# The state buffer of a bidirectional scan stored chunk-major instead of group-major

## What was changed

The buffer becomes X[r, k, l, g], with the 32 groups innermost, and the scan's small operands (`zz`, `q12`, `a8`) become [.., l, g]. A second view `Xe` names the same memory as [r, g, l, k] for the copies, whose order of elements stays as it was. In the scan, one operand had steps of 792 bytes (g) and 132 bytes (l) and now has 32 adjacent floats for each lane. In the copies, a run of 32 chunks had been adjacent and now has a step of 768 bytes. The number of instructions of scan and copies and the sizes of their tiles stay. One wait of VectorE on its own earlier instructions is added ahead of the first `xb`, and the host reads the final states in the new order.

```diff
@@ -117,9 +117,9 @@
         self.cc = sb("cc", [128, 8, 2], F32)
         self.sc = sb("sc", [128, 8, 2], BF16)
         self.mcol = sb("mcol", [128, 2, 2, 8, 2], F32)
-        self.zz = sb("zz", [128, 2, 32, 3], F32)
-        self.q12 = sb("q12", [128, 2, 2, 32, 3], F32)
-        self.a8 = sb("a8", [128, 2, 2, 32, 3], F32)
+        self.zz = sb("zz", [128, 2, 3, 32], F32)
+        self.q12 = sb("q12", [128, 2, 2, 3, 32], F32)
+        self.a8 = sb("a8", [128, 2, 2, 3, 32], F32)
         self.fo = [sb(f"fo{i}", [96, 128], F32) for i in range(2)]
         self.nmx = sb("nmx", [128, 4], F32)
         self.Z = sb("Z", [128, 2, 2, 12], F32)
@@ -157,8 +157,9 @@
         self.xin = [X[:, 12288 + i * 2048:14336 + i * 2048].bitcast(F32) for i in range(4)]
         self.uaA = X[:, 0:4096].rearrange("p (g s m) -> p g s m", s=8, m=16)
         self.uaB = X[0:64, 4096:8192].rearrange("p (g s m) -> p g s m", s=8, m=16)
-        self.Xp = X[:, 0:25344].bitcast(F32).rearrange("p (r g l k) -> p r g l k", r=2, g=32, l=6)
-        self.Xq = X[:, 0:25344].bitcast(F32).rearrange("p (r a k) -> p r a k", r=2, k=33)
+        self.Xp = X[:, 0:25344].bitcast(F32).rearrange("p (r k l g) -> p r k l g", r=2, k=33, l=6)
+        self.Xq = X[:, 0:25344].bitcast(F32).rearrange("p (r k a) -> p r k a", r=2, k=33)
+        self.Xe = X[:, 0:25344].bitcast(F32).rearrange("p (r k l g) -> p r g l k", r=2, k=33, l=6)
         self.za = [X[:, 22016 + i * 1536:23552 + i * 1536] for i in range(2)]
         self.tmp = [X[:, 16896 + i * 1024:17920 + i * 1024].bitcast(F32) for i in range(4)]
         self.Qt = [[X[:, (2 * i + m) * 1536:(2 * i + m + 1) * 1536] for m in range(2)] for i in range(2)]
@@ -478,7 +479,7 @@
                 i = 2 * ri + tr
                 b = 6 + i % 2
                 take(b)
-                e.transpose(K.bank(b)[0:96, 0:128], K.Xq[:, ri, 96 * tr:96 * tr + 96, 32], K.identf[:]).then_inc(*q.up("finT", h, i))
+                e.transpose(K.bank(b)[0:96, 0:128], K.Xq[:, ri, 32, 96 * tr:96 * tr + 96], K.identf[:]).then_inc(*q.up("finT", h, i))
                 frees[b] = [("fo", h, i)]
 
     def glu():
@@ -855,7 +856,7 @@
             for ri in range(2):
                 q.wait_ge("X", h, blk, pair, ri)
                 g0 = 4 * blk + 2 * pair
-                copy(K.Xq[0:64, ri, 6 * g0:6 * g0 + 12, 1:33], K.bank(2 * pair + ri)[0:64, 0:384].rearrange("q (a k) -> q a k", k=32),
+                copy(K.Xe[0:64, ri, g0:g0 + 2, :, 1:33], K.bank(2 * pair + ri)[0:64, 0:384].rearrange("q (g l k) -> q g l k", g=2, l=6),
                      "XF", h, blk, pair, ri)
 
     def tok(kind, n2, tt):
@@ -882,7 +883,7 @@
             q.wait_ge("YB", 0, 6 + blk)
         q.wait_ge("scan", h)
         for ri in range(2):
-            copy(K.Sb[blk % 2][0:64, ri].rearrange("q g (l k) -> q (g l) k", k=32), K.Xq[0:64, ri, 24 * blk:24 * blk + 24, 0:32], "SbF", h, blk)
+            copy(K.Sb6[blk % 2][0:64, ri], K.Xe[0:64, ri, 4 * blk:4 * blk + 4, :, 0:32], "SbF", h, blk)
 
     def gelu(h, blk):
         kt = 4 * h + blk // 2
@@ -1302,19 +1303,19 @@
                 q.wait_ge("X", h, blk, pair, ri)
                 g0 = 4 * blk + 2 * pair
                 p = K.bank(2 * pair + ri)[64:128, 0:384].rearrange("q (g l k) -> q g l k", g=2, l=6)
-                e.tensor_copy(out=K.Xp[64:128, ri, g0:g0 + 2, 0:2, 1:33], in_=p[:, :, 0:2, ::-1]).then_inc(*q.up())
-                e.tensor_copy(out=K.Xp[64:128, ri, g0:g0 + 2, 2:6, 1:33], in_=p[:, :, 5:1:-1, ::-1]).then_inc(*q.up("XB", h, blk, pair, ri))
+                e.tensor_copy(out=K.Xe[64:128, ri, g0:g0 + 2, 0:2, 1:33], in_=p[:, :, 0:2, ::-1]).then_inc(*q.up())
+                e.tensor_copy(out=K.Xe[64:128, ri, g0:g0 + 2, 2:6, 1:33], in_=p[:, :, 5:1:-1, ::-1]).then_inc(*q.up("XB", h, blk, pair, ri))
 
     def scan(h):
         g0 = 32 * h
-        e.tensor_copy(out=K.a8[:, 0], in_=K.A8[:, 0, g0:g0 + 32].unsqueeze(1).unsqueeze(3).to_broadcast([128, 2, 32, 3])).then_inc(*q.up())
-        e.tensor_copy(out=K.a8[:, 1, 0], in_=K.A8[:, 1, g0:g0 + 32].unsqueeze(2).to_broadcast([128, 32, 3])).then_inc(*q.up())
+        e.tensor_copy(out=K.a8[:, 0], in_=K.A8[:, 0, g0:g0 + 32].unsqueeze(1).unsqueeze(1).to_broadcast([128, 2, 3, 32])).then_inc(*q.up())
+        e.tensor_copy(out=K.a8[:, 1, 0], in_=K.A8[:, 1, g0:g0 + 32].unsqueeze(1).to_broadcast([128, 3, 32])).then_inc(*q.up())
         q.wait_own()
         e.tensor_scalar_mul(out=K.a8[:, 1, 1], in0=K.a8[:, 1, 0], scalar1=-1.0).then_inc(*q.up())
         if h:
             q.wait_ge("SbF", 0, 7)
-        e.memset(K.Xp[:, :, :, 0:2, 0], 0.0).then_inc(*q.up())
-        e.tensor_copy(out=K.Xp[:, :, :, 2, 0], in_=K.h0[:, :, g0:g0 + 32]).then_inc(*q.up())
+        e.memset(K.Xp[:, :, 0, 0:2, :], 0.0).then_inc(*q.up())
+        e.tensor_copy(out=K.Xp[:, :, 0, 2, :], in_=K.h0[:, :, g0:g0 + 32]).then_inc(*q.up())
         for blk in range(8):
             for pair in range(2):
                 for ri in range(2):
@@ -1323,16 +1324,16 @@
         for s, (l0, nl) in enumerate([(0, 3), (3, 1), (4, 1), (5, 1)]):
             ls = slice(l0, l0 + nl)
             if s:
-                e.tensor_scalar_mul(out=K.Xp[:, :, :, l0, 0], in0=K.Xp[:, :, :, l0 - 1, 32], scalar1=K.keep[:, 0:1]).then_inc(*q.up())
+                e.tensor_scalar_mul(out=K.Xp[:, :, 0, l0, :], in0=K.Xp[:, :, 32, l0 - 1, :], scalar1=K.keep[:, 0:1]).then_inc(*q.up())
                 q.wait_own()
-            zz = K.zz[:, :, :, 0:nl]
-            zz2 = zz.unsqueeze(1).to_broadcast([128, 2, 2, 32, nl])
+            zz = K.zz[:, :, 0:nl, :]
+            zz2 = zz.unsqueeze(1).to_broadcast([128, 2, 2, nl, 32])
             for k in range(32):
-                e.tensor_tensor(out=zz, in0=K.Xp[:, :, :, ls, k], in1=K.Xp[:, :, :, ls, k + 1], op=ALU.add).then_inc(*q.up())
+                e.tensor_tensor(out=zz, in0=K.Xp[:, :, k, ls, :], in1=K.Xp[:, :, k + 1, ls, :], op=ALU.add).then_inc(*q.up())
                 q.wait_own()
-                e.tensor_tensor(out=K.q12[:, :, :, :, 0:nl], in0=K.a8[:, :, :, :, 0:nl], in1=zz2, op=ALU.mult).then_inc(*q.up())
+                e.tensor_tensor(out=K.q12[:, :, :, 0:nl, :], in0=K.a8[:, :, :, 0:nl, :], in1=zz2, op=ALU.mult).then_inc(*q.up())
                 q.wait_own()
-                e.tensor_tensor(out=K.Xp[:, :, :, ls, k + 1], in0=K.q12[:, 0, :, :, 0:nl], in1=K.q12[:, 1, ::-1, :, 0:nl], op=ALU.add).then_inc(*q.up())
+                e.tensor_tensor(out=K.Xp[:, :, k + 1, ls, :], in0=K.q12[:, 0, :, 0:nl, :], in1=K.q12[:, 1, ::-1, 0:nl, :], op=ALU.add).then_inc(*q.up())
                 q.wait_own()
         q.mark("scan", h)
 
@@ -1344,8 +1345,8 @@
         q.wait_own()
         for ri in range(2):
             gs = slice(4 * blk, 4 * blk + 4)
-            e.tensor_copy(out=K.Sb6[blk % 2][64:128, ri, :, 0:2, ::-1], in_=K.Xp[64:128, ri, gs, 0:2, 0:32]).then_inc(*q.up())
-            e.tensor_copy(out=K.Sb6[blk % 2][64:128, ri, :, 5:1:-1, ::-1], in_=K.Xp[64:128, ri, gs, 2:6, 0:32]).then_inc(*q.up("SbB", h, blk))
+            e.tensor_copy(out=K.Sb6[blk % 2][64:128, ri, :, 0:2, ::-1], in_=K.Xe[64:128, ri, gs, 0:2, 0:32]).then_inc(*q.up())
+            e.tensor_copy(out=K.Sb6[blk % 2][64:128, ri, :, 5:1:-1, ::-1], in_=K.Xe[64:128, ri, gs, 2:6, 0:32]).then_inc(*q.up("SbB", h, blk))
 
     def ga_t(h, k4):
         kt = 4 * h + k4
@@ -1536,6 +1537,7 @@
     q.wait_ge("ugTA", 7)
     q.wait_ge("ugTB", 7)
     q.wait_ge("sQ", 7)
+    q.wait_own()
     for blk in range(8):
         xb(0, blk)
     scan(0)
@@ -2090,8 +2092,8 @@
                 y_sample[b] = one
             dst[seqs[0]][POS2] = a[1024:1280]
             dst[seqs[-1]][POS2] = a[1280:1536]
-        fo = np.asarray(r["fout"], np.float32).reshape(2, 2, 2, 16, 6, 2, 64)
-        fo = fo.transpose(1, 4, 5, 0, 2, 3, 6).reshape(2, 6, 2, 64, 64)
+        fo = np.asarray(r["fout"], np.float32).reshape(2, 2, 2, 3, 32, 2, 64)
+        fo = fo.transpose(1, 2, 3, 5, 0, 4, 6).reshape(2, 6, 2, 64, 64)
         for s, fwd, bwd in lanes:
             for dst, part in ((s_re, fo[0]), (s_im, fo[1])):
                 dst[s, 0], dst[s, 1] = part[fwd, 0], part[bwd, 1]
```

## What the kernel has to compute

```python
xr = jnp.einsum('blgn,gpn->blgp', uf, bbr)
xi = jnp.einsum('blgn,gpn->blgp', uf, bbi)
xr = xr.at[:, t0].add(ar * h0r - ai * h0i)
xi = xi.at[:, t0].add(ar * h0i + ai * h0r)
_, _, hr, hi = lax.associative_scan(_ssm_combine, (arb, aib, xr, xi), reverse=(d == 1), axis=1)
y = y + einsum('blgp,gnp->blgn', hr, c_re[d]) - einsum('blgp,gnp->blgn', hi, c_im[d])
```

## The kernel as it stood

| | us |
|---|---|
| median of three runs | 2286.08 (2282.81 to 2372.52) |
| the profiled execution | 2300.02 |
| its span on the slowest core (7) | 2298.5 |
| VectorE busy in the span | 1290.5 (56%) |
| TensorE busy in the span | 1518.3 (66%) |
| ScalarE busy in the span | 790.8 (34%) |
| share of the chain that ended last: TensorE, VectorE, issue | 39%, 34%, 11% |

### Its profile

The page is one execution under the profiler, slowest core; times in us unless marked ns, Lnnn a source line. Parts: engine busy times, 40 slices in busy tenths (PEclk is TensorE's granted clock), DMA queues, the critical chain, the costliest instruction groups (busy, mean ns, idle before and its releaser), DMA issues.

```text
span 2298.5 us, 26207 instructions; the slowest of 8 cores (2269.6 to 2298.5 us)
## 1 busy us (share of the span) xinstructions
PE 1518.3 (66%) x7964; PEld 776.6 (34%) x7964; DVE 1290.5 (56%) x2478; ACT 790.8 (34%) x1551; POOL 84.0 (4%) x126
## 2 busy tenths in 40 slices
PE   0128788876911810277666666665937998999986
PEld 0023334333401500133333443333414444444433
DVE  0266564666876877538776677775872322111158
ACT  0252222223301600235766666664224332111111
POOL 0000000001200000010000000000000000000000
PEclk9658777877955965586565555556978999999998
DMA  8901322336900300077111122211361111222243
GB/s 146 190 32 33 79 67 77 108 108 160 192 26 15 107 21 0 24 164 131 35 32 45 29 48 42 49 44 37 101 154 41 19 28 30 47 38 40 43 144 128
DMA packets 81177, 164.22 MB, mean 71 GB/s; under 512 B 37448, under 2 KB 43336, under 8 KB 74384
## 3 DMA queue, kind: packets, MB, share of 16 engines
q0 software_dynamic: 23568, 61.82, 16.5%
q1 hardware_dynamic: 57472, 100.73, 13.6%
HBM read 169.37 MB, written 51.79 MB: 96 GB/s over the span
## 4 chain that ended last, share of the span: by engine, by line
PE 39%; DVE 34%; issue 11%; ACT 6%; DMA 6%; SPq 2%; DVEq 1%; POOL 0%; ACTq 0%; POOLq 0%
PE m_ps L696 7%; DVE m_q L1333 4%; DVE m_zz L1331 4%; DVE m_X L1335 4%; PE m_ps L611 4%; PE m_ps L685 4%; DVE m_X L1395 3%; PE m_ps L531 3%; DMA m_X<-xin 3%; DVE m_X L1132 3%; PE m_ps L515 3%; PE m_ps L648 3%; PE m_ps L457 2%; DVE m_nmx L1381 2%; DVE m_stats L1090 2%
## 5 line engine op out<-in xcount | busy, mean ns | idle before, releaser
L742 ACT ACTIVATE m_Y<-m_ps 128x640 bf16<-128x640 bf16 (+4 forms) x304 | 190.1, 654 | 391.1 <-PE m_ps L531 139.2
L1381 DVE TENSOR_REDUCE m_nmx<-m_ps 128x1 f32<-128x1280 f32 (+1 forms) x192 | 216.4, 1132 | 94.7 <-PE m_ps L515 57.5
L936 ACT ACTIVATE m_X<-m_ps,m_nmx 128x1280 bf16<-128x1280 f32 (+1 forms) x192 | 200.1, 1042 | 17.1 <-DVE m_nmx L1381 16.4
L515 PE MATMUL m_ps<-m_X 68*128 68x512 bf16 (+1 forms) x384 | 153.7, 535 | 40.4 <-ACT m_X L936 37.7
L696 PE MATMUL m_ps<-m_X,m_wr 128*128 128x512 bf16 x768 | 175.3, 382 | 2.4 <-DMA m_X<-m_U 2.4
L531 PE MATMUL m_ps<-m_identb,m_X 128*128 128x128 bf16 x704 | 86.8, 297 | 132.4 <-DVE m_X L1395 111.8
L481 PE MATMUL m_ps<-m_identf,m_X 128*96 128x128 f32 x8 | 2.8, 427 | 236.2 <-DVE m_X L1335 235.6
L1513 DVE SCALAR_TENSOR_TENSOR m_Y<-m_ps,m_bfno,m_X 128x512 bf16<-128x512 f32 x48 | 36.0, 751 | 216.5 <-PE m_ps L696 216.5
L742 ACT ACTIVATE m_X<-m_ps 128x128 f32<-128x128 f32 (+3 forms) x216 | 86.2, 426 | 131.1 <-PE m_ps L457 39.7
L531 PEld LDWEIGHTS m_ps<-m_identb,m_X 128*128 128x128 bf16 x704 | 65.7, 133 | 177.1 <-issue 176.9
L1395 DVE SCALAR_TENSOR_TENSOR m_X<-m_X,m_cmb 128x1280 bf16<-128x1280 bf16 (+1 forms) x96 | 114.8, 1196 | 10.1
(11 more groups left out here) (183 smaller groups left out, 2535.6 us busy)
## 6 DMA issues: line engine op xcount, KB each, us to landing
m_X<-xin SPq DMA_DIRECT2D x24, 512.0 KB, 8.2
m_wr<-wmod POOLq DMA_DIRECT2D x12, 1024.0 KB, 21.7
m_wr<-win_e POOLq DMA_DIRECT2D x12, 1024.0 KB, 12.0
m_wr<-win_o POOLq DMA_DIRECT2D x8, 1024.0 KB, 14.5
m_wr<-wfno POOLq DMA_DIRECT2D x8, 1024.0 KB, 10.0
nk<-m_X SPq DMA_DIRECT2D x24, 256.0 KB, 2.1
nv<-m_Y SPq DMA_DIRECT2D x24, 256.0 KB, 2.9
zs<-m_Y SPq DMA_DIRECT2D x16, 384.0 KB, 2.7
```

The source lines that it names most:

```text
L515: mm = e.matmul(K.bank(3 * m, 3)[:, c0:c0 + n], lhsT=Qt[0:68, qs], rhs=Kt[0:68, c0:c0 + n], start=True, stop=True)
L742: e.activation(out=out, in_=in_, func=AF.Copy, scale=scale).then_inc(*q.up(*label))
L936: e.activation(out=K.Pm[i % 2][m][:, 0:n], in_=K.bank(3 * m, 3)[:, 0:n], func=AF.Exp, bias=K.nmx[:, c:c + 1], scale=1.0, accum_out=K.Z[:, ...
L1381: e.reduce_max(out=K.nmx[:, c:c + 1], in_=K.bank(3 * m, 3)[:, 0:256 if kind else 1280], axis=AX.X, negate=True).then_inc(*q.up("nm", i, m))
```

## Timing with the edit

The edit saved 0.82% of the run time.

The changed kernel is faster by 0.8%: its time is 0.9918 of the time before (95% interval 0.9899 to 0.9938), which on 2286.14 us is 18.7 us (14 to 23 us). Some executions of both kernels are disturbed (up to 2379.84 us after and 2372.52 us before), so the ratio is taken from undisturbed runs and the two medians, 2287.14 and 2286.14 us, are not compared.

What follows compares the result with a forecast made beforehand. The prediction took VectorE's chain of dependent scan instructions to bound the kernel where the change acts. About 48 us gained in the scans and 36 us lost in the copies made -12 us: 2274 us, range 2244 to 2304 us.

Steps and rivals of the forecast that it cites:

- two scans: Scan steps on VectorE: reads and writes from 518 to about 355 ns and 273 to about 219 ns, 41.6 us off.
- The multiplication of a single lane: One-lane multiplication in VectorE's scan, 329 ns: may gain some 40 ns, 7.9 us in all.
- The price of the copies: Copies that get the scan's step pay 0.85 ns an element more; ScalarE's evictions go from 526 to about 850 ns.
- VectorE's evictions: VectorE's evictions of 256 elements, given the scan's step, go from 431 to about 650 ns.
- Its casts: VectorE's casts, 424 ns for 512 elements, lose more than its evictions; no size given.
- Ahead of the first scan: Stretch up to the first scan: VectorE's evictions add about 10 us.
- Between the scans: Stretch between the scans: ScalarE is busy for 38.8 of 41.7 us, so it grows by about 20 us.
- Behind the second scan: Stretch after the second scan: the longer copies add perhaps 6 us.
- The slower outcome: Strided copies cost two and a half times contiguous ones; all three stretches grow, about 65 us against 45 gained: 2306 us.
- the faster one: Copies out of PSUM: if the scatter costs nothing, the time is near 2250 us.

## Afterwards

### Why the prediction was right

**The cause.** The kernel became 0.8% faster, 18.7 us, where 12 us and a change within 2% had been forecast: 2286 us x 0.9918 is 2267 us, inside the range of 2244 to 2304 us. The change moves the long step of a shared buffer from the scan's instructions to the copies around it. Groups side by side shorten each dependent VectorE instruction of the scan: two scans fell from 177.6 and 177.4 us to 153.2 and 153.3 us. Chunks apart lengthen the copies, and ScalarE's set the end of two of the three stretches around the scans, so that 29 us are given back. With the new order used by the scan alone the kernel took 0.9787 of the time before; with it used by the copies alone, 1.0122; with both, 0.9918.

**The scan was priced rightly.** The prediction took 1.91 ns an element and 151 ns fixed from two sizes of the strided read, took 1.06 ns an element from the multiplication of contiguous operands, and forecast 355 and 219 ns and a total of about 49 us. (Its terms make 41.6 + 7.9 = 49.5 us; its sum used 48.) The trace shows 358 and 225 ns and 48.5 us in the two scans. As the scan is a chain of dependent instructions with no other work on VectorE, each nanosecond came through whole. The multiplication of a single lane, for which 40 ns were expected, gave 37 ns (329 to 292 ns). With only the small operands rearranged, it fell to the same 293 ns, and the reads of the large buffer took 504 and 271 ns, far from 358 and 225 ns, so 20 of the 24 us a scan come from the large buffer's step.

The Trainium skill says in "SBUF — State Buffer" (section "Door 1: The DMA port swizzle") that SBUF has lines of 16 bytes, that each access which crosses to a new line pays, and that the step that is free depends on the type, for f32 4 values. The trace agrees with the penalty as far as it reaches, though no run shows the length of a line: adjacent floats cost (358 - 225) / 128 = 1.04 ns an element, steps of 132 and 792 bytes (518 - 273) / 128 = 1.91 ns, and a step of 128 bytes in place of 768 left ScalarE's copies of states at 1504 ns beside 1502 ns; only VectorE's casts told these two steps apart (644 and 711 ns). On the free step the trace differs: at a step of 3 floats the one-lane multiplication took 329 ns, with adjacent floats 293 ns.

**The price of the copies held for ScalarE.** The prediction assumed that the copies pay the same 0.85 ns an element more, which makes some 850 ns of ScalarE's eviction of 384 elements. These are ScalarE's copies between the scans before, core 0:

```profile
L742 ACT ACTIVATE m_X<-m_ps 64x384 f32<-64x384 f32 x32 | 13.5, 570 | 0.0
L742 ACT ACTIVATE m_Y<-m_X 64x768 bf16<-64x768 f32 x16 | 12.8, 887 | 0.0
```

The evictions went from 570 to 889 ns, (889 - 570) / 384 = 0.83 ns an element, and the copies of states from 887 to 1502 ns, 0.80 ns an element. Evictions that follow one another overlap: 32 of 889 ns filled 22.5 us, so that the busy time grew by 9.0 us, where 32 x 319 ns are 10.2 us. VectorE's evictions were overestimated: about 650 ns forecast for one of 256, 574 ns measured, (574 - 431) / 256 = 0.56 ns an element. Its casts lost more than its evictions, as forecast (711 - 424 = 287 ns), at the same 0.56 ns an element. Why VectorE's copies pay less than the 0.85 ns is not shown.

**The three stretches were mis-sized, in both directions.** This is the difference between the forecast of -12 us (-13.5 us by its terms) and the measured -19 us:

| stretch | forecast | measured, core 0 |
|---|---|---|
| two scans | -49.5 | -48.5 |
| ahead of the first scan | +10 | +1.9 |
| between the scans | +20 | +17.2 |
| behind the second scan | +6 | +10.3 |

The stretch ahead was 8 us too dear and the one behind 4 us too cheap. That such errors partly cancel is luck; each was small beside the range of 30 us to either side.

- *Ahead of the first scan* the forecast added up the extra time of VectorE's single instructions. But its evictions overlap. In the timeline of VectorE before, one pair of evictions follows the other after 0.55 us (starts at 525.46, 526.00 and 526.55 us), although the two last 0.30 and 0.43 us; after the change it is 0.64 us (540.31, 540.96, 541.60 us), although they last 0.36 and 0.57 us. So 0.2 us more work in a pair cost 0.1 us of time, about 3 us in 32 pairs, and a part of that went into waits for TensorE that were there before: VectorE was busy for 19.36 of 23.0 us before and for 22.16 of 24.9 us after.
- *Between the scans* the reason given, that ScalarE is busy for nearly the whole stretch, was right. ScalarE's busy time went from 38.52 to 56.73 us and the stretch from 42.0 to 59.2 us; TensorE, at a mean granted clock of 0.73 of full speed (0.85 before), was busy for 37.09 us of it only. With ScalarE's copies put back it fell to 50.1 us; with VectorE's put back it stayed at 59.3 us.
- *Behind the second scan* the forecast gave 6 us without a working. Its own 0.85 ns an element makes 10.4 us of ScalarE's 16 copies of 768, and nothing hid them: 10.1 us more busy time (26.41 to 36.54 us) became 10.3 us of time. With ScalarE's copies put back the stretch took 40.8 us on core 0, as before the change, and 43.8 to 46.1 us on the other seven cores, so that 2 to 3 us of the loss stay open there.

The slower outcome that the prediction named, copies at two and a half times their price in all three stretches, did not come about: ScalarE's copies grew 1.6 to 1.7 times and VectorE's scatter stood behind them. Putting VectorE's copies back brought the kernel to 0.9909, no clear gain on 0.9918. Nor did the faster one, about 2250 us if the copies out of PSUM cost nothing more: they cost both engines 143 to 319 ns each.

### What to carry to other kernels

When a layout is turned round, price both sides from two sizes of one instruction: the slope tells what an element costs at that step. Carried over to the side that inherits the step, it is an estimate: here it held for ScalarE (0.80 and 0.83 ns, 0.85 forecast) and was too high for VectorE (0.56 ns). Count the gain in full where the instructions depend on each other one by one, and count the loss only on the engine that ends each stretch last. Where two engines share the copies of a stretch, look first at the one that the windows show busy throughout: here ScalarE's copies in the old order alone brought another 0.76% (0.9842 beside 0.9918), VectorE's nothing clear. As that kernel permutes the forward states, this is what cheaper copies on ScalarE could bring, not a kernel to use.

### What the runs showed of the hardware

- A step of 12 bytes between floats already costs VectorE something: the one-lane multiplication of 128 elements took 329 ns with it in all operands and 293 ns without, 0.28 ns an element. Steps of 132 and 792 bytes cost the scan's reads 0.75 ns an element (273 and 225 ns for 64 elements) to 0.83 ns (518 and 358 ns for 192).
- Reading strided f32 and writing bf16, VectorE paid a tenth less at a step of 128 bytes than at 768 (644 and 711 ns for 512 elements); for ScalarE the two steps cost the same (1504 and 1502 ns for 768 elements). The runs don't show why.
- A strided write alone costs a scan instruction as much as two strided reads: with the small operands contiguous and the large buffer in its old order, the one-lane write took 272 ns and the one-lane read of two chunks 271 ns.
- Evictions without a dependence overlap on both engines, so that their durations add up to more than their time: VectorE's pair of 0.30 and 0.43 us came every 0.55 us, and ScalarE's 32 evictions of 889 ns filled 22.5 us.
